# Weight slices split two at a time, two of eight up-projection slices left in plain fp32, silu and gate one block later

**Profiler page.** The page is one execution under the profiler, slowest core; times in us unless marked ns, Lnnn a source line. Parts: engine busy times, 40 slices in busy tenths (PEclk is TensorE's granted clock), DMA queues, the critical chain, the costliest instruction groups (busy, mean ns, idle before and its releaser), DMA issues. The chain is left out here.

```text
span 501.7 us, 7977 instructions; the slowest of 8 cores (496.3 to 501.7 us)
## 1 busy us (share of the span) xinstructions
PE 462.0 (92%) x2881; PEld 390.9 (78%) x2881; DVE 375.0 (75%) x722; ACT 255.5 (51%) x490; POOL 84.8 (17%) x57
## 2 busy tenths in 40 slices
PE   0779899999999999999999989959899999989997
PEld 0224588888888998888788767659799999989997
DVE  2439798784899973660089978946799999999992
ACT  2545270442015672351233357635699787888750
POOL 0006060000000002220244000650002322324000
PEclk9987989999999999999999999979899999999999
DMA  8988829504555991540170145649568876767731
GB/s 224 329 271 271 263 81 282 196 0 169 168 173 166 316 336 59 168 148 21 66 122 1 65 129 160 180 136 311 232 198 307 253 247 218 252 215 253 234 137 50
DMA packets 26568, 92.90 MB, mean 185 GB/s; under 512 B 3220, under 2 KB 4116, under 8 KB 26016
## 3 DMA queue, kind: packets, MB, share of 16 engines
q1 hardware_dynamic: 25648, 90.41, 56.5%
q10 hardware_dynamic: 720, 1.45, 1.0%
q0 software_dynamic: 160, 0.52, 0.3%
HBM read 90.41 MB, written 1.96 MB: 184 GB/s over the span
## 5 line engine op out<-in xcount | busy, mean ns | idle before, releaser
L242 DVE TENSOR_TENSOR low_slices<-raw_slices,high_slices 128x512 fp32r<-128x512 f32 x89 | 57.8, 697 | 8.7 <-ACT high_slices L235 8.4
L235 ACT ACTIVATE high_slices<-raw_slices 128x512 fp32r<-128x512 f32 x94 | 54.6, 624 | 7.9 <-PE pj_unit L269 4.0
L813 DVE SCALAR_TENSOR_TENSOR pj_mod_acc<-raw_slices,keep_csilu,pj_mod_acc 128x512 f32<-128x512 f32 x56 | 42.6, 761 | 11.2 <-DMA raw_slices<-in_stream 5.3
L269 PE MATMUL fi_acc<-fi_h,more_high_slices 128*128 128x296 f32 x172 | 44.6, 348 | 2.1 <-DVE fi_h L1720 2.1
L269 PE MATMUL fi_acc<-fi_h,high_slices 128*128 128x296 f32 x180 | 45.1, 340 | 0.0
L1535 POOL TENSOR_TENSOR fi_g<-fi_gx,fi_g 128x296 fp32r<-128x296 f32 x11 | 26.1, 2377 | 110.2 <-ACT fi_g L1664 110.2
L266 PE MATMUL fi_acc<-fi_h,low_slices 128*128 128x148 f32 x180 | 41.4, 235 | 2.0 <-DVE low_slices L242 2.0
L242 DVE TENSOR_TENSOR more_low_slices<-raw_slices,more_high_slices 128x512 fp32r<-128x512 f32 x59 | 37.2, 682 | 6.3 <-ACT more_high_slices L235 3.2
L266 PE MATMUL fi_acc<-fi_h,more_low_slices 128*128 128x148 f32 x172 | 40.2, 238 | 0.9 <-DVE more_low_slices L242 0.9
L242 POOL TENSOR_TENSOR low_slices<-raw_slices,high_slices 128x512 fp32r<-128x512 f32 x14 | 23.8, 1710 | 80.7 <-DVE high_slices L233 44.2
L266 PEld LDWEIGHTS fi_acc<-fi_h,low_slices 128*128 128x128 f32 x180 | 34.1, 191 | 2.6 <-DVE low_slices L242 2.6
(11 more groups left out here) (308 smaller groups left out, 1288.1 us busy)
## 6 DMA issues: line engine op xcount, KB each, us to landing
raw_slices<-in_stream SPq DMA_DIRECT2D x129, 512.0 KB, 5.5
more_raw_slices<-in_stream SPq DMA_DIRECT2D x22, 512.0 KB, 4.8
tokens<-in_xT SPq DMA_DIRECT2D x4, 1024.0 KB, 12.7
mx_bias<-in_bias SPq DMA_DIRECT2D x16, 192.0 KB
fi_x<-in_x_own SPq DMA_DIRECT2D x1, 592.0 KB, 5.2
mx_state<-in_start SPq DMA_DIRECT2D x1, 516.0 KB, 4.8
out_new_state<-mx_state SPq DMA_DIRECT2D x1, 516.0 KB
out_new_v<-values SPq DMA_DIRECT2D x1, 512.0 KB
```

Of the source, the lines that this page charges most:

```text
L235: eng.activation(self.parts(i)[0], raw, ACT.Copy).then_inc(self.hi_act, 1)
L242: eng.tensor_tensor(lo, self.raw_at(PLACE["w", i]), hi.bitcast(F32), ALU.subtract)\
L269: mm = pe.matmul(out, a[0], b, start=first, stop=last)
L813: dve.scalar_tensor_tensor(out=to, in0=raw, scalar=csilu[:, k:k + 1], in1=to, op0=ALU.mult, op1=ALU.add).then_inc(w.mod_used, 1)
```

**Starting point.**

- median of 3 runs: 504.2 us (503.97 to 504.76)
- profiled execution: 503.46 us, span of its slowest core 501.7 us
- spans of the 8 cores: 496.3 to 501.7 us
- busy over the span: TensorE 92%, VectorE 75%, ScalarE 51%, GpSimd 17%
- end of the mixer to the first out-projection product: 328.5 to 335.2 us
- out-projection: 335.2 to 353.5 us
- second norm: 353.5 to 360.2 us
- up-projection: 360.2 to 453.0 us
- down-projection: 453.1 to 498.7 us

**Task.**

```python
h = rmsnorm(x, norm1_g) * (1 + sc1) + sh1
out = mixer(h, ...)             # neighbourhood attention and a two-way mLSTM, then @ w_out
x = x + g1 * out
h = rmsnorm(x, norm2_g) * (1 + sc2) + sh2
x = x + g2 * conv_ffn(h, w_up, conv_w, conv_b, w_down)

def conv_ffn(h, w_up, conv_w, conv_b, w_down):
    u = h @ w_up                                     # (T, 1024) @ (1024, 2 * 2816)
    up = jnp.pad(u, ((0, 0), (1, 1), (0, 0)))
    u = up[:, :-2] * conv_w[0] + up[:, 1:-1] * conv_w[1] + up[:, 2:] * conv_w[2] + conv_b
    gate, val = jnp.split(u, 2, axis=-1)
    return (jax.nn.silu(gate) * val) @ w_down        # (T, 2816) @ (2816, 1024)
```

**Patch.** From the out-projection on a split works on two slices in one instruction of 128 x 1024. In each block of eight up-projection slices the last two are not split: TensorE multiplies the raw slice with an unsplit fp32 copy of the tokens. The ring of split slices holds 10 slices in the mixer and then 14 (it was 9, then 19), in tensors of their own; the ring of raw slices grows to 26 (it was 18). Ten slices are prepared in the mixer, as five pairs, in turns 11, 12, 13, 15 and 17 (it was nine, in turns 10 to 18). No slices are split between the columns of x1 any more. ScalarE does silu of a block, and with it the work that follows, one block later, GpSimd splits no weights in `finish`.

```diff
-S, S_LATE = 9, 19
-R, R_LATE = 12, 18
+S, S_MIX, S_END = 9, 10, 14
+R, R_END = 12, 26
+WHOLE = (KT - 2, KT - 1)
...
+def whole(i):
+
+    return UP_AT <= i < DOWN_AT and (i - UP_AT) % KT in WHOLE
...
+LATE_PAIRS = [i for i in range(OUT_AT, SPLITS, 2) if not whole(i)]
...
+    def late_act(self, act, pairs):
+
+        for q in pairs:
+            act.activation(*self.wait_late(act, q), ACT.Copy).then_inc(self.late_hi, 1)
+
+    def late_low(self, eng, pairs):
+
+        for q in pairs:
+            eng.wait_ge(self.late_hi, q + 1)
+            hi, lo = self.late_pair(q)
+            eng.tensor_tensor(lo, self.raw_at(PLACE["w", LATE_PAIRS[q]], 2), hi.bitcast(F32), ALU.subtract).then_inc(self.late_lo, 1)
...
-        PRE = range(OUT_AT, OUT_AT + S)
+        PRE = range(S_MIX // 2)
...
-        PRE_FROM = 10
+        PRE_TURNS = (11, 12, 13, 15, 17)
...
-            w.pool(pool, PRE)
+            w.late_low(pool, PRE)
...
-                if PRE_FROM <= n < PRE_FROM + S:
-                    w.dve(dve, [PRE[n - PRE_FROM]])
+                if n in PRE_TURNS:
+                    dve.tensor_copy(*w.wait_late(dve, PRE_TURNS.index(n))).then_inc(w.late_hi, 1)
...
-                    w.wait_low(pe, i)
                     if b == 0:
                         pe.wait_ge(h2_lo, k + 1)
-                    for c in range(4):
-                        mm = rank(banks[b % 2], i, c, h2[:, k, :, :], k == 0, k == KT - 1)
+                    if whole(i):
+                        raw = w.wait_raw(pe, ("w", i))
+                        for c in range(4):
+                            mm = pe.matmul(banks[b % 2][:, c, 0:OWN], raw[:, c * P:(c + 1) * P], h2_whole[:, WHOLE.index(k), :], start=False, stop=(k == KT - 1))
+                    else:
+                        w.wait_low(pe, i)
+                        for c in range(4):
+                            mm = rank(banks[b % 2], i, c, h2[:, k, :, :], k == 0, False)
...
             for b in range(U):
                 take_lows(b)
-                w.act(act, next_slices(b)[:HALF])
+                if b:
+                    silu(b - 1)
+                w.late_act(act, next_pairs(b)[:1])
+                centre(b)
                 if b:
                     high_g(b - 1)
-                centre(b)
-                w.act(act, next_slices(b)[HALF:])
-                silu(b)
+                w.late_act(act, next_pairs(b)[1:])
+            silu(U - 1)
             high_g(U - 1)
...
-            w.dve(dve, EARLY[:KT])
+            w.late_low(dve, EARLY[:4])
             dve.wait_ge(w.released, OUT_AT + KT)
             gated(x1, range(4), banks[0], G1, x1_done, xo)
-            gated_by_columns(x1, banks[1], G1, x1_done, xo, x1_cols, OUT_AT + 2 * KT, lambda k: w.dve(dve, after_column(k)))
+            w.late_low(dve, EARLY[4:6])
+            gated_by_columns(x1, banks[1], G1, x1_done, xo, x1_cols, OUT_AT + 2 * KT)
...
                 if b:
                     gate(b - 1)
-                w.dve(dve, next_slices(b)[:HALF])
+                w.late_low(dve, next_pairs(b)[:1])
                 sides(b)
-                w.dve(dve, next_slices(b)[HALF:])
+                w.late_low(dve, next_pairs(b)[1:])
```

More of the change, by code:

```diff
@@ L114, with pair_slots, late_turn @@
 DOWN_AT = UP_AT + UP_BLOCKS * KT
[L117 to L128, removed]
+def pair_slots(pairs, grow):
+    slot, before, fresh, oldest, made = [], [], [], [], 0
+    for q in range(pairs):
+        for at, n in grow:
+            if q == at:
+                fresh.extend(range(made, n))
+                made = n
+        before.append(None if fresh else oldest.pop(0))
+        slot.append(fresh.pop(0) if fresh else slot[before[q]])
+        oldest.append(q)
+    return slot, before
+def whole(i):
+    return UP_AT <= i < DOWN_AT and (i - UP_AT) % KT in WHOLE
+LATE_PAIRS = [i for i in range(OUT_AT, SPLITS, 2) if not whole(i)]
+def late_turn(i):
+    return LATE_PAIRS.index(i - i % 2)
+RAW_END = (PLACE["w", OUT_AT + S_MIX] + R) // 2
+PAIR_SLOT, PAIR_BEFORE = pair_slots((len(STREAM) + 1) // 2, ((0, R // 2), (RAW_END, R_END // 2)))
+LATE_SLOT, LATE_BEFORE = pair_slots(len(LATE_PAIRS), ((0, S_MIX // 2), (S_MIX // 2, S_END // 2)))
 def mod_at(part, k):
@@ L141, in mod_turn, with early_on_pool @@
     return (MOD_ON_TENSOR if b in MOD_ON_TENSOR else MOD_ON_VECTOR).index(b)
[L144 to L149, removed]
+def early_on_pool(i):
+    return i % 2 == 1 and i < GATE_N + KT
 def count(which, i, value=True):
@@ L174, in __init__, with early, late @@
         self.raw = ctx.enter_context(nc.sbuf_tensor("raw_slices", [P, R, BLK], F32))
+        sem = lambda name: ctx.enter_context(nc.semaphore(name))
+        self.raw_in = [sem(f"raw_in{j}") for j in range(R_END // 2)]
+        self.mod_used, self.mod_taken = sem("mod_used"), sem("mod_taken")
+        self.hi_act = sem("hi_act")
+        self.lo_dve, self.lo_pool = sem("lo_dve"), sem("lo_pool")
+        self.late_hi, self.late_lo = sem("late_hi"), sem("late_lo")
+        self.released = sem("released")
+        self.more = ExitStack()
+        self.loaded = 0
+    def early(self, nc, ctx):
         self.hi = ctx.enter_context(nc.sbuf_tensor("high_slices", [P, S, BLK], F32R))
         self.lo = ctx.enter_context(nc.sbuf_tensor("low_slices", [P, S, BLK], F32R))
[L177 to L183, removed]
+    def late(self, nc):
+        more = self.more.enter_context
+        self.late_parts = [[more(nc.sbuf_tensor(name, [P, S_MIX, BLK], F32R)) for name in ("late_high_slices", "late_low_slices")]]
     def grow(self, nc, ctx):
-        self.raw_more = ctx.enter_context(nc.sbuf_tensor("more_raw_slices", [P, R_LATE - R, BLK], F32))
-        self.hi_more = ctx.enter_context(nc.sbuf_tensor("more_high_slices", [P, S_LATE - S, BLK], F32R))
-        self.lo_more = ctx.enter_context(nc.sbuf_tensor("more_low_slices", [P, S_LATE - S, BLK], F32R))
+        self.raw_more = ctx.enter_context(nc.sbuf_tensor("more_raw_slices", [P, R_END - R, BLK], F32))
+        self.late_parts.append([ctx.enter_context(nc.sbuf_tensor(name, [P, S_END - S_MIX, BLK], F32R)) for name in ("more_high_slices", "more_low_slices")])
     def raw_at(self, place, n=1):
@@ L195, in raw_at, with late_pair @@
         return ring[:, at:at + n, :] if n > 1 else ring[:, at, :]
+    def late_pair(self, q):
+        at = 2 * LATE_SLOT[q]
+        (hi, lo), at = (self.late_parts[0], at) if at < S_MIX else (self.late_parts[1], at - S_MIX)
+        return hi[:, at:at + 2, :], lo[:, at:at + 2, :]
     def parts(self, i, cols=slice(0, BLK)):
-        at = SPLIT_SLOT[i]
-        return (self.hi[:, at, cols], self.lo[:, at, cols]) if at < S else (self.hi_more[:, at - S, cols], self.lo_more[:, at - S, cols])
+        if i < OUT_AT:
+            return self.hi[:, i % S, cols], self.lo[:, i % S, cols]
+        hi, lo = self.late_pair(late_turn(i))
+        return hi[:, i % 2, cols], lo[:, i % 2, cols]
     def load(self, sp, until):
@@ L205, in load @@
             q = self.loaded
-            before = 2 * q - (R if 2 * q < RAW_LATE else R_LATE)
-            for e in STREAM[max(before, 0):max(before + 2, 0)]:
-                if e[0] == "w":
+            before = PAIR_BEFORE[q]
+            for e in [] if before is None else STREAM[2 * before:2 * before + 2]:
+                if e[0] == "w" and whole(e[1]):
+                    sp.wait_ge(self.released, e[1] + 1)
+                elif e[0] == "w":
                     self.wait_low(sp, e[1])
@@ L222, in wait_low @@
     def wait_low(self, eng, i):
[L223 to L233, removed]
-        else:
-            eng.activation(self.parts(i)[0], raw, ACT.Copy).then_inc(self.hi_act, 1)
@@ L237, in low @@
[L237 to L243, removed]
+        if i >= OUT_AT:
+            eng.wait_ge(self.late_lo, late_turn(i) + 1)
+        else:
+            pool = early_on_pool(i)
+            eng.wait_ge(self.lo_pool if pool else self.lo_dve, count(early_on_pool, i, pool))
@@ L245, in act, with low @@
     def act(self, act, slices):
         for i in slices:
-            if not high_on_vector(i):
-                self.high(act, i)
+            raw = self.wait_raw(act, ("w", i))
+            if i >= S:
+                act.wait_ge(self.released, i - S + 1)
+            act.activation(self.parts(i)[0], raw, ACT.Copy).then_inc(self.hi_act, 1)
+    def low(self, eng, i):
+        eng.wait_ge(self.hi_act, i + 1)
+        hi, lo = self.parts(i)
+        return eng.tensor_tensor(lo, self.raw_at(PLACE["w", i]), hi.bitcast(F32), ALU.subtract)
@@ L250, in dve @@
     def dve(self, dve, slices):
         for i in slices:
[L252 to L255, removed]
+            if not early_on_pool(i):
+                self.low(dve, i).then_inc(self.lo_dve, 1)
     def pool(self, pool, slices):
         for i in slices:
-            if low_on_pool(i):
-                self.low(pool, i)
+            if early_on_pool(i):
+                self.low(pool, i).then_inc(self.lo_pool, 1)
@@ new lines, in wait_late @@
+    def wait_late(self, eng, q):
```

(49 more changed lines are left out.)

**Outcome.** Run time went down by 1.0%.

The changed kernel takes 499.45 us (median of 4 runs, 498.85 to 500.24) against 504.48 us for the kernel before in the same comparison: a ratio of 0.990, with a 95% interval of 0.988 to 0.992. The forecast was 501.5 us with a range of 498.5 to 505. The measured time lies in the range; the gain of 5.0 us is nearly twice the forecast one of 2.7. Two executions further down, one of 520.97 us and one of 548.36 us, fell into a slower state in which the cores of one die show a lower granted clock, and are left out of the medians and ratios.

A forecast was written before the change was run, and what follows sets the result against it. The prediction took TensorE to set the last 167 us (out-, up- and down-projection), with VectorE also full in the up stage. Its terms: 504.2 - 4.1 - 1.0 + 0.4 + 2.0 = 501.5 us, between 498.5 and 505.

The forecast's parts named there:

- What bounds the stage: Up stage: TensorE busy 86.16 of 89 us, VectorE 88.61; VectorE's block falls from 9.6 to 7.8 us, against TensorE's 8.
- The 4.1 us of waits: Up stage: TensorE's waits for low parts made by VectorE, 2.6 and 1.5 us, should go; nearly all that can be regained.
- Plain fp32 products: Up stage: on TensorE each takes as long as the pair it replaces; 88 of them add at most 0.4 us.
- The second norm 1 us earlier: Between the columns of x1: fewer subtractions there bring the second norm about 1 us forward.
- Something comes back at the end of the mixer: Mixer end: two-slice last cast and subtraction end 1.5 us later; VectorE beside a busy GpSimd may cost another 0.5 us.
- The way to the slower side: Mixer: four paired casts on a busy GpSimd take 2.6 us each for 0.8, costing 7 us, about 507; slower has chance 0.18.

**Why the time fell, and by more than was forecast.**

The main cause of the measured gain is VectorE's work per up-projection block. The kernel before splits eight slices per block; VectorE needed 8.84 us for that and the block's convolution, gate and sums, where TensorE can do a block in 7.9 us. The lead given by the ring of split slices was used up a little past the middle of the up stage, and from then on TensorE waited in every block, into the down stage. With two of eight slices left unsplit and little else changed (one place fewer in the ring of split slices), VectorE's block was held at TensorE's 7.94 us, the waits were gone, up and down stages together fell from 138.2 us to 132.8, and the kernel took 499.96 us against 505.55 (ratio 0.989, as the full change has 0.990). With all of the change but the unsplit slices, VectorE's block was 8.43 us and the kernel took 503.91 us (ratio 0.998).

Point by point:

- **What bounds the stage.** The forecast saw TensorE nearly full, VectorE full as well, and TensorE waiting for lows: right. It gave VectorE 9.6 us a block before and 7.8 after, from sums of durations and an estimate of 4.2 us for all but the lows. VectorE's real pace was 8.84, and 7.30 in the changed kernel in a block in which it caught up. The durations of the 18 rows of a block before add up to 10.15 us, but each starts about 0.08 us ahead of the end of the one before it. So 9.6 was neither the sum nor the pace; the forecast fall of 1.8 us was near the measured 1.5.
- **The 4.1 us of waits as the most that can be got back.** This is the step that was mis-sized. Up and down stages together gave 5.5 us (138.2 to 132.7, in the mean of the cores). The idle time that is booked to a wait understates the stall, as these rows of TensorE on core 3 before the change show:

```profile
439.00 0.34 PE L269 MATMUL fi_acc<-fi_h,more_high_slices 128*128 128x296 f32 x1
439.18 0.23 PE L266 MATMUL fi_acc<-fi_h,more_low_slices 128*128 128x148 f32 x1
439.25 0.34 PE L269 MATMUL fi_acc<-fi_h,more_high_slices 128*128 128x296 f32 x1
440.23 0.34 PE L266 MATMUL fi_acc<-fi_h,more_low_slices 128*128 128x148 f32 x1 [0.65 <-DVE more_low_slices L242]
440.41 0.34 PE L269 MATMUL fi_acc<-fi_h,more_high_slices 128*128 128x296 f32 x1
```

  With no wait, a low product starts 0.18 us after the high product ahead of it, and the next high product 0.07 us after that. Here it is 0.98 and 0.18 us: a loss of 0.80 and another of 0.11, and the view booked 0.65. A whole block of TensorE's agrees: 8.83 us with a wait, 7.91 without. On core 3 six such waits and a shorter one at first, booked as 4.1 us, cost 6.1; in the mean of the cores 5.8 us are lost. Less the 0.4 that the plain fp32 products cost (next point), and with a first block shorter by 0.1, this makes the 5.5 measured. The Trainium skill says of this in "Perfetto Trace Analysis", section "Tensor Engine Instruction (MATMUL, LD_WEIGHTS)", that the end of a TensorE row is estimated by the profiler and not observed. The trace agrees in that consecutive rows overlap: a product of 0.34 us was followed after 0.18.
- **Plain fp32 products give TensorE nothing, and cost it next to nothing.** The forecast put at most 0.4 us on them: right. The sixteen instructions of a block's eight products start 0.125 us apart, so 0.25 us a product, as for a pair of a high and a low one. A block without waits took 7.95 us after and 7.91 before: 0.04 us a block, 0.4 in all. The Trainium skill gives true FP32 four passes through the array ("FP8 and Floating Point Precision", section "TensorE Precision Notes"); worked out from that as an estimate, four passes of 148 columns at 2.4 GHz are 0.247 us, and the trace agrees with 0.25.
- **The second norm 1 us earlier.** Right in direction: with no slices split between the columns of x1, the way from the first transpose to the up stage fell by 0.6 us, from 25.9 to 25.3.
- **Something comes back at the end of the mixer.** The forecast was 2.0 us, and the stretch from turn 10 of the mixer to GpSimd's last low grew by 2.2, from 21.7 to 23.9. The agreement is in part luck. Other executions with the same mixer code gave 22.3 for the old and 23.4 and 23.7 for the new one, and the way to the size was mostly another. The forecast put 1.5 us on the last cast and subtraction, because they are of two slices, and 0.5 on VectorE beside a busy GpSimd. But a paired cast took only 0.68 us, with no conflict, and GpSimd's last pair 2.34 us with VectorE idle beside it, less than two single ones at 1.26. The time went into VectorE's products of modulation slices. They take 0.72 us alone; the kernel before already had most of them at 1.5 to 1.6 beside GpSimd's subtraction of one slice, and beside a paired one they took up to 2.65. With GpSimd's pairs done in two instructions, the stretch fell from 23.9 to 22.7 us. The Trainium skill has this rule in "SBUF — State Buffer", section "Who interferes with whom": a VectorE instruction with two inputs in SBUF and a GpSimd instruction that reads SBUF share a port under an exclusive lock, and the one that comes second waits. The trace agrees: the product has both large inputs in SBUF, and in the changed kernel it ended 0.55 us after GpSimd's instruction whenever it started behind it, and took 0.72 us where it started first. In the kernel before one product on each core took 0.72 us though it started behind; there GpSimd's subtraction, which had met an earlier product, was the one held up, and took 3.16 us for one slice. `mx_prob`, whose first input isn't in SBUF but in PSUM, took 0.95 us with GpSimd busy or idle.
- **The way to the slower side**, four paired casts of 2.6 us each on a busy GpSimd, did not come about. The products ahead of the casts waited GpSimd out, and the casts found it idle. A conflict of the kind was there, on another instruction.

Added up by stage, the forecast had -2.7 us and the traces about -4: 1.8 more from the up and down stages, 0.4 less from the norm, 0.2 more lost in the mixer. Another 0.3 lies in code ahead of turn 10 that the change leaves alone, and the rest of the 5.0 us between the mean of the cores and the slowest core. These last are no effect that any run ties to the change.

The other parts of the change, the larger instructions, the larger raw ring and the later silu, are not needed for the gain as long as the two slices stay unsplit. With the six slices of a block split one by one, VectorE's pace was 7.50 us, still under TensorE's 7.95, and the up stage took the same 89.0 us. That kernel as a whole took 501.66 us (ratio 0.993), from a later start of the closing function, which none of the runs explains. The later silu and the raw ring were not tried each by itself.

**What to carry to other kernels.**

Where two engines are both full, compare their pace per block, from one recurring row to the next, with the consumer's pace where it doesn't wait. The stalls begin only once the buffered lead is used up, so the difference per block is the thing to remove, by taking a little work off the slower engine. (A deeper ring of split slices would give a longer lead; it was not tried.) Price a stall by the distance of starts, not by the idle time of the view of the waits. Before merging small instructions on GpSimd into large ones, look for VectorE instructions beside them that have two SBUF inputs: in the changed kernel each product that started behind a large one lasted until half a microsecond after its end.

**What the hardware showed that was not expected.**

- A plain fp32 product of 128x128 weights with 148 columns (two instructions, 0.25 us in all) costs TensorE no more than an fp32r pair of 296 and 148 columns (0.25 us), and needs no high and low parts from ScalarE and VectorE.
- GpSimd's subtraction of 128x1024 took 2.8 to 2.9 us beside VectorE, and that of 128x512 mostly 1.7 to 1.8 us, so pairing saved GpSimd about 0.6 us a pair, and made the VectorE products behind it up to 1.1 us longer.
- VectorE's subtraction of 128x1024 took 1.21 us, where two of 128x512 in a row took 1.28. A block of VectorE's agrees: 7.30 us with six slices in pairs and 7.50 one by one, 0.07 us a pair.
- GpSimd's low part of the gate product, the same instruction in all kernels, took 2.38 us in the mean before and 1.06 after. With silu in its old place and only the two slices left unsplit it took 1.17 us in most blocks, so the later silu isn't needed for that.
- That instruction costs VectorE time as well: in the up stage before, the product of VectorE's that met its end took 0.94 us, where its neighbours took 0.36. About half a microsecond of each block's 8.84 is such a wait.
